# Asking for the first two heads' projection weights ahead of the scaling of hT

### What does this kernel compute?

```
mod = silu(c) @ w_ada + b_ada            # shift1, scale1, gate1, shift2, scale2, gate2
h = rmsnorm(x, g_norm_mix) * (1 + scale1) + shift1
q, k, v, cb, cc, cx, g_a, g_b = split(h @ w_in)
# mixer A: 12 heads of 128, windows and dilations (128,1) (512,4) (2048,16), ALiBi, softmax;
#          the three groups are merged by their softmax denominators into 4 x 128 channels
# mixer B: cb * causal_conv3(cc * cx)
merged = sigmoid(g_a + ba) * (o_attn @ w_branch_attn) + sigmoid(g_b + bb) * (conv @ w_branch_conv)
x = x + gate1 * (merged @ w_out)
x = x + gate2 * (relu(h2 @ w_mlp_in)^2 @ w_mlp_out)    # h2: normed, modulated x
out = rmsnorm(x, g_norm_final)
```

### Which lines change?

GpSimd's program gets a wait for `xn` at 24, that is until VectorE has normed 24 of the 32 tiles, at its very start, and behind it the requests for the weights of heads 0 and 1. They are taken out of their old place behind the four scalings. Nothing else differs.

```
     def pool(self, E):
         sem, io = self.sem, self.io
+        E.wait_ge(sem('xn'), 24)
+        self.pool_wq(E, 0)
+        self.pool_wq(E, 1)
         self.wait_free(E, 'modc')
         self.wait_free(E, ('xT', NT - 2))
         self.wait_free(E, ('xT', NT - 1))
         for k in range(1, 8, 2):
             E.tensor_scalar(out=self.hT[:, k, :], in0=self.hT[:, k, :], scalar1=self.modc[:, k:k + 1],
                             scalar2=self.modc[:, 8 + k:9 + k], op0=ALU.mult, op1=ALU.add).then_inc(sem('mod_pool'), 1)
-        self.pool_wq(E, 0)
-        self.pool_wq(E, 1)
         for hi in range(12):
             if hi + 2 < 12:
                 self.pool_wq(E, hi + 2)
```

### What does the profiler show before the change?

One profiled execution on the slowest core, in us unless ns is written; L12 is line 12 of the kernel. 1 busy time (PEld: TensorE's weight loads), 2 busy tenths in 40 slices (PEclk: granted clock), 3 DMA queues, 4 the chain that ended last, 5 costly groups with the idle time before them and its releaser, 6 DMA issues.

```text
span 2734.8 us, 36973 instructions; the slowest of 8 cores (2711.7 to 2734.8 us)
## 1 busy us (share of the span) xinstructions
PE 2529.9 (93%) x12772; PEld 1197.9 (44%) x12772; DVE 1073.0 (39%) x1593; ACT 837.0 (31%) x1360; POOL 249.8 (9%) x380
## 2 busy tenths in 40 slices
PE   5775998998988869999999999999999999999998
PEld 1132554554544434444444444444444444444443
DVE  1231245354462463453543543543323333233332
ACT  2342443535435331313313313232212122122121
POOL 0002121111010002111111111110000000000000
PEclk8866999999999999999999999999999999999999
DMA  8748558464898236555555555645110201102001
GB/s 247 238 131 177 43 53 71 43 56 43 89 112 98 87 135 204 180 186 208 177 186 196 188 191 176 228 164 200 62 47 32 77 20 58 47 31 78 31 32 47
DMA packets 178967, 319.19 MB, mean 117 GB/s; under 512 B 98274, under 2 KB 114786, under 8 KB 175458
## 3 DMA queue, kind: packets, MB, share of 16 engines
q1 hardware_dynamic: 81444, 274.88, 30.3%
q0 software_dynamic: 97344, 41.95, 15.9%
HBM read 306.84 MB, written 82.31 MB: 142 GB/s over the span
## 4 chain that ended last, share of the span: by engine, by line
PE 88%; DMA 4%; ACT 3%; DVE 2%; issue 2%; POOL 1%; SPq 0%; another core or an unknown queue 0%; DVEq 0%; ACTq 0%; POOLq 0%
PE ps L278 18%; PE ps L432 16%; PE ps L420 16%; PE ps L362 11%; PE ps L373 8%; PE ps L386 4%; PE ps L397 4%; DMA big<-x 3%; PE ps L379 2%; PE ps L188 2%; PE ps L292 1%; DMA big<-w_in 1%; PE ps L322 1%; PE ps L340 1%; ACT big L448 1%
## 5 line engine op out<-in xcount | busy, mean ns | idle before, releaser
L278 PE MATMUL ps<-big 128*128 128x512 bf16 x2304 | 530.9, 383 | 35.1 <-DMA big<-w_in 35.1
L432 PE MATMUL ps<-big 128*128 128x512 bf16 x2048 | 443.3, 379 | 13.6 <-DVE big L820 13.6
L420 PE MATMUL ps<-big 128*128 128x512 bf16 x2048 | 443.7, 379 | 0.0
L362 PE MATMUL ps<-big 128*128 128x512 bf16 x1536 | 338.3, 381 | 6.9 <-DMA big<-wcb 6.9
L278 PEld LDWEIGHTS ps<-big 128*128 128x128 bf16 x2304 | 220.8, 99 | 280.2 <-issue 47.8
L432 PEld LDWEIGHTS ps<-big 128*128 128x128 bf16 x2048 | 199.8, 98 | 257.1 <-issue 17.3
L420 PEld LDWEIGHTS ps<-big 128*128 128x128 bf16 x2048 | 200.4, 98 | 241.4
L820 DVE TENSOR_TENSOR big<-ps,big 128x512 bf16<-128x512 f32 x256 | 176.1, 691 | 239.2 <-ACT big L621 239.2
L621 ACT ACTIVATE big<-ps 128x512 f32<-128x512 f32 x256 | 151.9, 597 | 268.2 <-PE ps L420 255.7
L362 PEld LDWEIGHTS ps<-big 128*128 128x128 bf16 x1536 | 150.2, 98 | 187.2 <-issue 11.4
L373 PE MATMUL ps<-big 128*128 128x512 bf16 x1024 | 231.5, 379 | 0.0
(11 more groups left out here) (106 smaller groups left out, 2254.5 us busy)
## 6 DMA issues: line engine op xcount, KB each, us to landing
big<-wgb SPq DMA_DIRECT2D x64, 896.0 KB, 5.4
big<-wcb SPq DMA_DIRECT2D x64, 768.0 KB, 5.2
big<-x SPq DMA_DIRECT2D x64, 512.0 KB, 8.5
big<-w_ada SPq DMA_DIRECT2D x12, 2048.0 KB, 11.5
x1s<-big SPq DMA_DIRECT2D x32, 512.0 KB, 2.7
big<-x1s SPq DMA_DIRECT2D x32, 512.0 KB, 3.3
out<-big SPq DMA_DIRECT2D x32, 512.0 KB, 2.6
big<-w_in POOLq DMA_DIRECT2D x36, 256.0 KB, 11.8
```

Source lines behind the costliest of these rows:

```text
L278: mm = E.matmul(self.psf(b), lhsT=w[:, k, m, :], rhs=self.hT[:, k, tc * 512:(tc + 1) * 512], start=k == 0, stop=k == 7)
L362: mm = E.matmul(self.psf(b), lhsT=self.wc[v % 3][:, k, (1, 2, 0)[m], :], rhs=self.hc[t % 2][:, k, :], start=k == 0, stop=k == 7)
L420: mm = E.matmul(self.psf(b), lhsT=self.w1[j // 4][:, k, (j % 4) * 128:(j % 4 + 1) * 128], rhs=self.h2[t % 2][:, k, :], start=k == 0, stop= ...
L432: mm = E.matmul(self.psf(b), lhsT=self.fT[:, j, i * 128:(i + 1) * 128], rhs=self.w2[j // 4][:, j % 4, half * 512:(half + 1) * 512], start= ...
```

### How fast was the old version?

| | |
|---|---|
| median of 3 runs | 2735.43 us (2728.03 to 3212.09) |
| the profiled execution | 2736.37 us |
| its span on the slowest core (core 7) | 2734.8 us |
| spans of the 8 cores | 2711.7 to 2734.8 us |
| mean granted TensorE clock, core 7 | 0.967 |
| TensorE, VectorE, ScalarE, GpSimd busy | 93%, 39%, 31%, 9% |
| moved by DMA | 319.19 MB, mean 117 GB/s |

### Did it help?

New time over old: 0.9921, so faster.

The changed kernel ran at 2712.61 us (median of 4), against 2736.24 us for the kernel before in the same comparison: a ratio of 0.9921, 95% interval 0.9899 to 0.9944. By a 2% bound that is "no change"; by its interval it is a small gain. So the change is worth 0.5 to 0.8%, 13 to 22 us, and the first comparison lies at the favourable end. The time forecast, 2712, was met; its working was not, as the trace shows.

The account below looks back on a forecast made before the run. TensorE, busy 93% of the span, was held by a 29.6 us stall for w_in at the first projection. 2736.37 - 24.3 + 1.0 = 2713.1 us, on the median's scale 2712 us; range 2701 to 2726.

Parts of the forecast that it names:

- The removed stall: At the first projection TensorE no longer waits for w_in but for GpSimd's last scaling: 24.3 us gained.
- The requests on GpSimd: Six early weight requests take 5.4 us, from 168.1 to 173.5, before GpSimd's scalings at 208.10: no cost on the path.
- The x loads: SyncE's loads of the last x tiles run beside the early requests and delay the end of the norms: 1.0 us lost.
- e: Extra time one x load takes beside the early requests, taken as 1.0 us; the norms' end moves by 2 x (e - 0.5).
- The upper bound of 10.6 us: Largest x-load loss allowed, from a load taking 10.0 us beside w_ada's two-megabyte transfers, e = 5.8.
- rival A: x loads beside the early requests are held up moderately, e between 2 and 7 us: about 2722 to 2724 us; chance 0.10.
- The freed stretch: From 223 us hT's stores have the transfer engines alone; the bias load behind them can only be earlier, 5 us of margin.
- The clock: Projections start at granted clock 0.5 with the same climb of about 4 us: cost 0, or 2 us either way.
- The other 5.5 us ... unchanged: L278's waits for weights outside the large stall, which depend on requests released by projection matmuls, cost the same as before.
- rival B: x loads at tiles 28 and 31 queue behind weight transfers; slower than before from e = 12.7, 2740 us at e = 15; chance 0.03.
- C: Early-requested data crawls until hT's stores start, or GpSimd makes requests late; 24.3 us not won, about 2735 us; chance 0.04.
- D: In the head stage the gain comes back through shifts against clock changes or casts: 2716 us, full give-back 2730 and over; chance 0.03.

Follow-up runs that it names:

- the later two: The changed kernel traced twice more without an edit, each compared with the kernel before: 0.9944 (median 2717.59 us) and 0.9951.
- the run with long rows: Changed kernel with its six early requests reading 128 rows of 1024 contiguous values instead of 1024 pieces of 128: 2719.44 us in the profiled execution, no ratio.
- the split: Four of eight w2 casts moved behind head 11's weight request: 0.9981 on the kernel before; 0.9899 and 0.9884 with the requests at the 32nd norm.
- the changed kernel's second trace: The changed kernel run once more without an edit, against the kernel before: 0.9944, median 2717.59 us.

### Why was the prediction right, and where it was not?

**The removed stall: right.** Predicted 24.3 us; measured 24.1 on core 7 and 23.8 as a mean. The first projection starts 0.35 us after the scaling ends on core 5 (216.56 + 14.96 = 231.52, 231.87), 0.2 us more than taken; on cores 2 and 4 it is 0.7 us. As forecast the scalings are what is late next. This holds in every variant with early requests.

**The requests on GpSimd: right.** Six in 5.61 us from 167.89, against 5.4 from 168.1. The weights were never late, even when asked for at 190 us, where the earlier trace rows's 35.5 us would have made them late. Without hT's stores beside them they landed in 5 to 18 us.

**The x loads: the term that was mis-sized.** The step "e = 1.0, 2 x (1.0 - 0.5) = 1.0 us" failed by its e. The form held: two lengthened loads in the chain, 10.47 - 4.2 = 6.3 and 7.81 - 4.2 = 3.6, each less 0.5 of slack, make 8.9 us, and ScalarE's waits for x add up to 8.8. (They are tiles 27 and 30, and not 28 and 31 as the prediction had it; all of tiles 27 to 31 were late.) I had read e from a bias load among requests (4.6 us) and from one-for-one packets in the middle of two long streams. Neither shows what a load meets that is issued behind six queued requests: on most cores it starts 4 to 7 us after its issue, and then moves beside them at nearly its usual pace. The upper bound of 10.6 us held in the first trace, where the loss was 7.0 to 9.3 us over the cores, but not in the later two, where it reached 11.2 and 12.5 us. That is rival A's mechanism and size, to which I had given 0.10; with this term at 8 to 9 us and nothing else the forecast would have been 2719 to 2720, about where the two later comparisons put the kernel (0.9944 and 0.9951 of 2735.43 are 2720 and 2722).

The Trainium skill's page "DMA: Bandwidth & Descriptors", section "Queues, rings and completion order", holds that an engine drains a whole packet of up to 64 descriptors from one queue before it changes. By that rule the start of a load is late, and the trace agrees in kind: 4 us without a packet of q1, then both queues by turns. The estimate made from it, e = 2.7 us, was nearer than mine and still less than half of the 6.3 us; the run with long rows, with a seventh of the pieces and nearly the same late start, does not bear out a count of descriptors as the measure.

**The freed stretch: right.** hT's eight stores landed in a median of 11.4 us (230 to 262 us), and the bias loads issued from 250 us in 7.7, long before VectorE's first addition at 281.82:

```profile
hTd<-big SPq DMA_DIRECT2D x8, 1024.0 KB, 11.4
big<-abias SPq DMA_DIRECT2D x2, 256.0 KB, 7.7
```

```profile
281.82 1.16 DVE L740 TENSOR_TENSOR big<-ps,big 128x384 f32<-128x384 f32 x2 [2.54 <-PE ps L324]
```

**The clock: nearly right.** It climbs about 6 us after the first projection instead of 4 (windows of core 5, granted clock third from the end), and the 160 matmuls up to the next break take 37.62 us against 36.71: 0.9 us lost, inside the 2 us allowed. Why the climb is longer was not tested.

```profile
234.00:236.00 2.00, 2.00 (x6) 0.70 (x5) 0.00 (x0) 0.46 (x1) 0.00 (x0) 0.50 1.03 328
236.00:238.00 2.00, 2.00 (x6) 0.69 (x5) 0.00 (x0) 0.14 (x1) 0.00 (x0) 0.55 1.05 351
238.00:240.00 2.00, 2.00 (x11) 0.91 (x10) 0.00 (x0) 0.60 (x1) 0.00 (x0) 1.00 1.04 338
```

**"The other 5.5 us ... unchanged": wrong, it is not constant.** It came and went with the execution, in both kernels. In the first comparison it was missing from the profiled run of the changed kernel and present in that of the kernel before, on the slowest core. Its size with the following lower clock is about 10 us on core 7. This and the x loads' 8 us nearly cancelled (core 7: 9.3 - 1.0 = 8.3 us more than forecast in the one, 9.9 less in the other): that the predicted time was met is luck, two misses and not its sum. The row of 35.4 us for a bias load among the w1 and w2 casts, read only as a far bound for rival B, was a sign of how long transfers wait there.

**Rivals.** A happened in its mechanism. B, slower than before, needed a load of 16.9 us; the longest of the chain was 10.5. C did not happen; its sign, a lengthened norm, is there once on every core: the one norm that ran while GpSimd wrote its six requests took 1.06 to 1.07 us and not 0.75. That is 0.3 of the 8.0 us. With three requests alone, or one at a time, no norm was lengthened. The Trainium skill, page "SBUF — State Buffer", section "Who interferes with whom", describes such a lock between the two engines, and the trace agrees to this extent. D, as a mechanism of the change, was not seen.

```profile
171.94 1.07 DVE L646 TENSOR_SCALAR big<-big 128x1024 bf16<-128x1024 f32 x1
```

### What carries over to other kernels?

When requests are moved ahead in time, look at the transfers of the other queue that will be issued *behind* them, and at their slack: a stream with 0.5 us of slack turns almost all of a late start into lost time. Place early requests after the last such transfer if the cover still suffices (here from the 24th norm to the 32nd: 8 us won back up to the first projection, and no stall for the weights), or spread them one by one. And before a small gain is put down to a change, compare the waits of all cores over more than one trace: here a wait that comes and goes was as large as the term in dispute.

### What was unexpected of the hardware?

- In the changed kernel's first trace the x loads of 512 KB that were issued next behind the six requests of GpSimd (tiles 27 to 29) started 3.9 to 6.8 us after their issue, instead of 0.9 to 1.5, and then moved at nearly their usual pace; those of tiles 30 and 31 started after 1.3 to 5.7 us. Three requests queued: 1.8 to 5.7 us for tiles 27 to 29, and the usual start for the last two; one at a time: 1.9 to 3.2 us for tiles 29 to 31.
- Of the neighbouring cores whose first projections start within 5 us of each other, both waited for the weights behind the w1 and w2 casts in 12 pairs of 13 (without the split); with 5 us or more between them, 10 pairs of 27 had a wait. In the changed kernel's second trace head 11's requests landed in a median of 73.1 us on core 0 (0.8 us apart), and in 61.5 us on core 2, whose pair was 5.8 us apart. Why the distance matters was not tested; a resource shared by the two cores would fit.

```profile
big<-w_in POOLq DMA_DIRECT2D x3, 256.0 KB, 73.1
```

```profile
big<-w_in POOLq DMA_DIRECT2D x3, 256.0 KB, 61.5
```
